# Turning attention's probability maps: TensorE products and a ScalarE copy, or VectorE blocks and moves by SyncE

**Trace summary.** The page is one execution under the profiler, slowest core; times in us unless marked ns, Lnnn a source line. Parts: engine busy times, 40 slices in busy tenths (PEclk is TensorE's granted clock), DMA queues, the critical chain, the costliest instruction groups (busy, mean ns, idle before and its releaser), DMA issues.

```text
span 1907.0 us, 26885 instructions
## 1 busy us (share of the span) xinstructions
PE 1898.0 (100%) x8654; PEld 1579.7 (83%) x8654; DVE 1409.7 (74%) x2296; ACT 1066.1 (56%) x1800; POOL 50.5 (3%) x54
## 2 busy tenths in 40 slices
PE   9999999999999999999999999999999999999998
PEld 7888888888888888888888888888888888888887
DVE  6666967777777777877766667777777777767665
ACT  7555545556555555556554557555555555555544
POOL 0000421000000000000000000000000000000000
PEclk9999999999999999999999999999999999999999
DMA  8846555665888778776665555677778777755653
GB/s 285 284 156 206 196 167 168 212 238 196 247 248 245 235 231 249 246 243 211 215 220 195 187 169 179 229 242 229 247 243 249 234 233 249 241 181 200 218 199 110
DMA packets 231984, 416.26 MB, mean 218 GB/s; under 512 B 13635, under 2 KB 54124, under 8 KB 231916
## 3 DMA queue, kind: packets, MB, share of 16 engines
q1 hardware_dynamic: 199804, 369.82, 59.5%
q10 hardware_dynamic: 32112, 45.55, 8.2%
HBM read 383.85 MB, written 24.13 MB: 214 GB/s over the span
## 4 chain that ended last, share of the span: by engine, by line
PE 98%; DVE 1%; ACT 0%; issue 0%; DMA 0%; DVEq 0%
PE ps L614 29%; PE ps L617 29%; PE ps L616 29%; PE ps L505 4%; PE ps L509 2%; PE ps L578 1%; DVE lo L1288 0%; PE ps L593 0%; PE ps L582 0%; PE ps L601 0%; PE ps L597 0%; PE ps L548 0%; PE ps L550 0%; PE ps L549 0%; PE ps L798 0%; PE ps L800 0%
## 5 line engine op out<-in xcount | busy, mean ns | idle before, releaser
L1288 DVE TENSOR_TENSOR lo<-raw,hi 128x512 fp32r<-128x512 f32 x1352 | 920.1, 696 | 461.0 <-ACT hi L867 449.2
L867 ACT ACTIVATE hi<-raw 128x512 fp32r<-128x512 f32 x1336 | 830.7, 629 | 764.5 <-PE ps L617 690.8
L614 PE MATMUL ps<-hi,h 128*128 128x512 f32 x1824 | 712.8, 391 | 0.3 <-DVE lo L1288 0.2
L617 PE MATMUL ps<-hi,h 128*128 128x512 f32 x1824 | 710.0, 389 | 0.0
L616 PE MATMUL ps<-lo,h 128*128 128x512 f32 x1824 | 709.8, 389 | 0.0
L617 PEld LDWEIGHTS ps<-hi,h 128*128 128x128 f32 x1824 | 342.3, 188 | 71.8
L614 PEld LDWEIGHTS ps<-hi,h 128*128 128x128 f32 x1824 | 342.4, 188 | 71.3 <-DVE lo L1288 1.1
L616 PEld LDWEIGHTS ps<-lo,h 128*128 128x128 f32 x1824 | 342.5, 188 | 70.1
L614 PE MATMUL ps<-hi,act 128*128 128x512 f32 x592 | 230.5, 389 | 0.0
L617 PE MATMUL ps<-hi,act 128*128 128x512 f32 x592 | 230.3, 389 | 0.0
L616 PE MATMUL ps<-lo,act 128*128 128x512 f32 x592 | 230.3, 389 | 0.0
(11 more groups left out here) (212 smaller groups left out, 1188.0 us busy)
## 6 DMA issues: line engine op xcount, KB each, us to landing
raw<-in_w_up SPq DMA_DIRECT2D x176, 1024.0 KB, 5.7
raw<-in_w_down SPq DMA_DIRECT2D x88, 1024.0 KB, 5.1
raw<-in_w_in SPq DMA_DIRECT2D x52, 1024.0 KB, 7.0
turned_rows<-sqt ACTq DMA_DIRECT2D x42, 512.0 KB, 5.9
sqacc<-turned_rows ACTq DMA_DIRECT2D x168, 128.0 KB, 6.0
raw<-in_w_out SPq DMA_DIRECT2D x16, 1024.0 KB, 7.4
raw<-in_w_in SPq DMA_DIRECT2D x16, 256.0 KB, 5.3
sqacc<-sqt SPq DMA_DIRECT2D x128, 32.0 KB, 1.8
```

The costliest lines, as they stand in the source:

```text
L614: pe.matmul(acc[:, t, :], xh, hi[:, kt, :], start=first and kt == 0, stop=False, skip_group_check=True)
L617: mm = pe.matmul(acc[:, t, :], xl, hi[:, kt, :], start=False, stop=last and kt == KT - 1, skip_group_check=True)
L867: a_.activation(out[:, kt, :], raw[:, slot, kt, :], ACT.Copy).then_inc(hi_done, 1)
L1288: ve.tensor_tensor(halves[1][:, kt, :], raw[:, slot, kt, :], halves[0][:, kt, :].bitcast(F32), ALU.subtract).then_inc(lo_done, 1)
```

**Starting point.**

| quantity | value |
|---|---|
| time, median of 3 (lowest to highest) | 1909.5 us (1909.44 to 1909.53) |
| span of the profiled execution | 1907.0 us |
| TensorE (PE) busy | 1898.0 us, 100% |
| VectorE (DVE) busy | 1409.7 us, 74% |
| ScalarE (ACT) busy | 1066.1 us, 56% |
| mean granted TensorE clock | 1.000 |
| mean DMA rate | 218 GB/s |

**Computes.**

```python
def diff_attention(q, k, v, rel_bias, lam, subln, lam_init):
    ...
        s = jnp.einsum('bmqd,bmkd->bmqk', qb, k) + jnp.moveaxis(bias, -1, 0).astype(jnp.float32)
        s = jnp.where(dist[None, None] >= 0, s, NEG_INF)
        p = jax.nn.softmax(s, axis=-1).reshape(B, H, 2, Q_BLOCK, S)
        a = p[:, :, 0] - lam * p[:, :, 1]
        return jnp.einsum('bhqk,bhkd->bhqd', a, v)
```

**Patch.** After VectorE has weighed the maps it transposes `am` in blocks of 32 x 32 into a new buffer, `am_blocks`. SyncE then moves the blocks between partitions with 16 transfers of 32 partitions x 96 elements into `amT`, before it issues the weights of unit `at+7`. The order of the columns that `flip` reversed is now reversed in the view that the attention product reads. The products with `flip`, the ScalarE copy and the load of `flip` are gone; `head_squares` no longer waits for that copy.

```diff
@@ -163,6 +163,7 @@
             dec = sb("dec", [P, 4, S], stack=mixer)
             sc = sb("sc", [P, 2, 384], stack=mixer)
             am = sb("am", [P, 384], stack=mixer)
+            am_blocks = sb("am_blocks", [P, 384], stack=mixer)
             amT = sb("amT", [P, 384], stack=mixer)
             sqo = sb("sqo", [P, 2, S], stack=mixer)
             sq_hi = sb("sq_hi", [P, S], F32R, stack=mixer)
@@ -172,7 +173,6 @@
             mt = sb("mt", [P, 2, S], stack=mixer)
             onehot = sb("onehot", [NB + 1, SPAN], stack=mixer)
             relb = sb("relb", [NB + 1, BD], stack=mixer)
-            flip = sb("flip", [P, P], stack=mixer)
             strip = sc[0:BD, 0, :]
             lamv = sb("lamv", [P, 4], stack=mixer)
             lamp = sb("lamp", [P, 4], stack=mixer)
@@ -183,7 +183,7 @@
             rden = sb("rden", [P, 4], stack=mixer)
         gate = bias
         CONSTS = [(relb[0:NB, :], rel_bias), (onehot[:, :], bucket_onehot), (lamv[:, :], lam),
-                  (ident[:, :], ident_in), (flip[:, :], flip_in), (sub[:, :], subln)]
+                  (ident[:, :], ident_in), (sub[:, :], subln)]
         TABLES = [(cos[:, :], rot_cos), (sin[:, :], rot_sin), (dec[:, :, :], decay), (pscale[:, :], pool_scale),
                   (pool_m[:, :, :], pool_matrix), (cw[:, :, :, :], conv)]
         N_CONST = len(CONSTS)
@@ -234,8 +234,8 @@
         inverted = sem("inverted")
         map1 = sem("map1")
         map2 = sem("map2")
-        turned = sem("turned")
-        turned_sb = sem("turned_sb")
+        am_turned = sem("am_turned")
+        am_there = [sem(f"am_there{i}") for i in range(4)]
         rotA = sem("rotA")
         rotated = sem("rotated")
         rscore_mm = sem("rscore_mm")
@@ -383,10 +383,23 @@
                                 sp.dma_start(quads_u[q * TURN:(q + 1) * TURN, b * S:(b + 1) * S],
                                              turned_u[b * TURN:(b + 1) * TURN, q * S:(q + 1) * S]).then_inc(quad_there[b], 16)
 
+            def move_maps(n):
+
+                for a, at in enumerate(ATTN_START):
+                    if n == at + 7:
+                        sp.wait_ge(am_turned, a + 1)
+                        if a:
+                            sp.wait_ge(head_mm, a)
+                        for q in range(4):
+                            for b in range(4):
+                                sp.dma_start(amT[q * TURN:(q + 1) * TURN, b * 96:(b + 1) * 96],
+                                             am_blocks[b * TURN:(b + 1) * TURN, q * 96:(q + 1) * 96]).then_inc(am_there[q], 16)
+
             win = tiles(w_in[0])
             for n in range(U_OUT):
                 c, kind = GROUPS[n // 4]
                 move_quads(n)
+                move_maps(n)
                 if kind == "f":
                     c += HALF * (n % 4 // 2)
                     sp.wait_ge(lo_done, KT * (n - 3))
@@ -649,30 +662,23 @@
                                    skip_group_check=True)
                 mm.then_inc(score_mm, 1)
 
-            def turn(a):
-
-                pe.wait_ge(map2, 2 * (a + 1))
-                if a:
-                    pe.wait_ge(ssq_kept, a)
-                for c in range(3):
-                    mm = pe.matmul(ps[:, 6, c * P:(c + 1) * P], am[:, c * P:(c + 1) * P], flip[:, :], start=c == 0,
-                                   stop=True, skip_group_check=True)
-                mm.then_inc(turned, 1)
-
             def attend(a):
 
-                pe.wait_ge(turned_sb, a + 1)
+                for q in range(4):
+                    pe.wait_ge(am_there[q], 64 * (a + 1))
                 pe.wait_ge(evacuated, 5 * (a // 2) + 5)
                 if a:
                     pe.wait_ge(head_kept, 2 * a)
                 v = vb[a // 2]
+
+                rows = amT[:, :].rearrange("p (b c s) -> p c b s", b=4, c=3)[:, :, ::-1, ::-1]
                 for t in range(2):
                     c = slice((a % 2) * HEAD_V + t * P, (a % 2) * HEAD_V + (t + 1) * P)
                     o = ps[:, 7, t * S:(t + 1) * S]
-                    pe.matmul(o[:, 0:P], v[:, 0, c], amT[:, 2 * P:3 * P], start=t == 0, stop=True,
+                    pe.matmul(o[:, 0:P], v[:, 0, c], rows[:, 2], start=t == 0, stop=True,
                               skip_group_check=True)
-                    pe.matmul(o[:, P:2 * P], v[:, 0, c], amT[:, 0:P], start=False, stop=False, skip_group_check=True)
-                    mm = pe.matmul(o[:, P:2 * P], v[:, 1, c], amT[:, P:2 * P], start=False, stop=True,
+                    pe.matmul(o[:, P:2 * P], v[:, 0, c], rows[:, 0], start=False, stop=False, skip_group_check=True)
+                    mm = pe.matmul(o[:, P:2 * P], v[:, 1, c], rows[:, 1], start=False, stop=True,
                                    skip_group_check=True)
                 mm.then_inc(head_mm, 1)
 
@@ -681,9 +687,7 @@
                 if n == 0:
                     pe.wait_ge(ones_rounded, 1)
                 pe.wait_ge(squares_lo, n + 1)
-                if n < 4:
-                    pe.wait_ge(turned_sb, n + 1)
-                else:
+                if n:
                     pe.wait_ge(ssq_kept, n)
                 pe.matmul(ps[:, 6, 0:S], ones_r[:, :], sq_hi[:, :], start=True, stop=False, skip_group_check=True)
                 pe.matmul(ps[:, 6, 0:S], ones_r[:, :], sq_lo[:, :], start=False, stop=True,
@@ -758,8 +762,6 @@
                 for a, at in enumerate(ATTN_START):
                     if n == at:
                         scores(a)
-                    if n == at + 2:
-                        turn(a)
                     if n == at + 3:
                         attend(a)
                 for r, at in enumerate(RET_START):
@@ -914,12 +916,6 @@
                         i = 2 * b + m
                         a_.activation(sc[:, m, cols], sc[:, m, cols], ACT.Exp, bias=negmx[:, i:i + 1],
                                       accum_out=den[:, i:i + 1]).then_inc(exped, 1)
-
-            def keep_turned(a):
-                sc_e.wait_ge(turned, a + 1)
-                if a:
-                    sc_e.wait_ge(head_mm, a)
-                a_.activation(amT[:, :], ps[:, 6, 0:384], ACT.Copy).then_inc(turned_sb, 1)
 
             def keep_head(n):
                 sc_e.wait_ge(head_mm, n + 1)
@@ -1032,8 +1028,6 @@
                     sc_e.dma_start(bias[:, :, :], bass.AP(scratch.tensor, 0, [[1, P], [SPAN, BD], [1, S]])
                                    ).then_inc(bias_in, 16)
                 for a, at in enumerate(ATTN_START):
-                    if n == at + 3:
-                        keep_turned(a)
                     if n == at + 4:
                         keep_head(a)
                 for r, at in enumerate(RET_START):
@@ -1411,13 +1405,22 @@
                 ve.tensor_scalar(rden[:, 1:4:2], rden[:, 1:4:2], lamv[:, 0:1], None, ALU.mult).then_inc(inverted, 1)
                 ve.wait_ge(inverted, 2 * a + 2)
                 if a:
-                    ve.wait_ge(turned, a)
+                    ve.wait_ge(am_turned, a)
                 for b, cols in enumerate((slice(0, S), slice(S, S + P))):
                     ve.tensor_scalar(am[:, cols], sc[:, 0, cols], rden[:, 2 * b:2 * b + 1], None, ALU.mult).then_inc(map1, 1)
                 ve.wait_ge(map1, 2 * a + 2)
                 for b, cols in enumerate((slice(0, S), slice(S, S + P))):
                     ve.scalar_tensor_tensor(am[:, cols], sc[:, 1, cols], rden[:, 2 * b + 1:2 * b + 2], am[:, cols],
                                             ALU.mult, ALU.add).then_inc(map2, 1)
+
+            def turn_maps(a):
+
+                ve.wait_ge(map2, 2 * (a + 1))
+                for q in range(4):
+                    if a:
+                        ve.wait_ge(am_there[q], 64 * a)
+                ve.transpose(am_blocks[:, :].rearrange("p (q c s) -> p q c s", q=4, c=3),
+                             am[:, :].rearrange("p (c q f) -> p q c f", c=3, q=4)).then_inc(am_turned, 1)
 
             def fold_head(n):
                 ve.wait_ge(head_kept, 2 * (n + 1))
@@ -1574,6 +1577,7 @@
                         softmax_front(a)
                     if n == at + 2:
                         softmax_back(a)
+                        turn_maps(a)
                     if n == at + 4:
                         fold_head(a)
                 for r, at in enumerate(RET_START):
```

**Forecast.** The prediction took TensorE to bound the kernel. Four waits of about 4.7 us make 19 us, less 2.6 us of removed products: plus 16.5, so 1926 us, range 1915 to 1936.

**Effect.** Run time went up by 1.3%.

The changed kernel takes 1935.07 us (median; 1934.15 to 1936.31), the kernel before 1909.51 us: 25.6 us more, a ratio of 1.0133 with a 95% interval of 1.0121 to 1.0144.

A forecast was written before the change was run, and what follows sets the result against it.

The forecast's parts named there:

- The mechanism: At each of four heads, SyncE issues 16 moves one after another and TensorE waits for them; slower by over 0.2%: chance 0.87.
- The wait: TensorE before each head's attention product: out of work at 95.7 us, data at 100.4, about 4.7 us a head, 19 in all.
- the block transpose: VectorE transposes 384 columns per head in an estimated 0.5 us, hidden because weight halves are ready over a microsecond ahead.
- the issue: SyncE issues 16 moves per head one after another, at 0.6 to 0.66 us each, ending near 98.6 us.
- the landing: Moved data arrive 1.8 us after issue, added behind the last issue's end: 100.4 us at the first head.
- strongest rival: Moves of 384 bytes a row issue in about 0.35 us; wait 0.4 us a head, 1908.5 us; no separate chance given.
- The saving: Six turning products per head leave TensorE, 0.6 to perhaps 0.7 us a head, 2.4 to 2.8 us over four heads.
- The weights issued late: Weights that SyncE issues behind the moves have several units of slack, so no cost was added.
- The clock: A clock falling in TensorE's idle gaps at the heads could add a few microseconds, left outside the sum.

**Why the prediction was right, and what it left out of its sum.**

**The main cause.** The forecast was 1926 us, in a range of 1915 to 1936, by a sum of four waits of TensorE for the moved maps less the products saved. The measured 1935.1 lies in the range by only 0.9 us, and no working led to that upper bound, so that part is luck. The mechanism was right; a term that the sum left out is as large as half the waits. The changed kernel is 25.6 us slower (1909.5 to 1935.1) because TensorE, which bounds this kernel, must now wait at each of the four heads for 16 moves that SyncE issues one after another. They take 10.0 us of issue, and a move lands 1.8 us after its issue begins, in a place where TensorE has about 7 us of other work. With every move left in place, but TensorE reading a tile that needed none of them, the kernel took 1906.8 us: all of the loss is that wait and what follows from it.

**The wait.** The prediction said 4.7 us a head, 19 in all. The trace has 4.50, 4.33, 4.58 and 4.72 of idle time, in all 18.1; counted as the prediction counted, from the moment at which the next product would have started (0.23 us after the last) to the first attention product, it is 18.8. Its terms held one by one: the block transpose was put at 0.5 us and took 0.58, hidden behind the lead that VectorE has over TensorE; the issue was put at 0.6 to 0.66 us a move and took 10.03 / 16 = 0.63; the landing was 1.8. The prediction added the landing behind the end of the last issue, but it counts from its start (98.76 us, with the data there at 100.54 and the product at 100.78), so it priced this path some 0.4 us too long. The price could be read from the moves that the kernel before already made for its other projections, although those move 32 KB each and these 12 KB: with a quarter of the bytes in each move, 16 moves still took 10.01 us. This also rules out the prediction's strongest rival, by which small moves issue in 0.35 us each and the changed kernel comes out 1 us ahead.

**The saving.** It was put at 2.4 to 2.8 us for the products with `flip`. The kernel whose TensorE waits for no move is 3.1 us faster than the one before by the times (1909.85 to 1906.79; its interval of 0.9976 to 0.9995 allows 1 to 4.6 us), 2.6 by the spans. The term stands.

**The weights issued late.** SyncE issues the weights behind the moves, up to 7.7 us later than before. The prediction gave them several units of slack, and they cost nothing measurable: in the kernel at 1906.8 us SyncE issues them behind the moves as well (98.84 us at the first head, against 99.39).

**The clock: the step that was mis-sized.** The sum came to plus 16.5 us and the measured change is plus 25.6. With the measured wait and saving the sum would be 18.8 less 3.1, plus 15.7; what is missing, about 10 us, is the term that the prediction named but left at "a few microseconds" outside the sum. TensorE's granted clock was 1.00 before each gap and 0.50 behind it, that is 1.2 in place of 2.4 GHz, and it stayed there for a few microseconds of work: at the first head the stretch from the attention products to the next weight product took 4.78 us instead of 2.57. At the second head one weight product still followed another after 0.43 us instead of 0.23 at 132.0 us, 5 us after work came back at 126.75. When the gaps were filled with 80 useless products of 0.23 us the clock stayed at 1.00 and the time fell from 1935.1 to 1926.2 us, so the clock costs at least those 8.9 us. From the other side, the traces add up: from the first attention product until the products have their old pace again, the changed kernel needs 2.1, 2.7, 2.1 and 2.5 us more at the four heads than the kernel with filled gaps, 9.4 in all; with 18.8 of waiting that makes 28.2, and 1935.1 less 1906.8 is 28.3. The reversed, strided view that the attention product now reads isn't it: without the gap the same view gave 275 ns a product, in place of 421.

The Trainium skill, in "TensorE: Matmul & The Clock Gate", section "HAM oscillation — how this bites in real kernels", says that waits for DMA between groups of products make the clock fall back to half each time; the four gaps here, each followed by a clock of 0.50, agree.

**What the traces told of the two halves.** Serial issue is the cause of the gap where it stands alone: with eight moves given to GpSimd, two of four heads had no wait, and the kernel took 1919.9 us. At the other two SyncE's own earlier moves and loads of 1 MB came first, the moves landed later (a median of 5.3 us), and TensorE waited 8.2 us. The Trainium skill, in "DMA: Bandwidth & Descriptors", section "Issuing engines are not separate DMA queues", says that issuing from several engines saves only the time on the sequencer, "which is usually small relative to the DMA itself". Here it isn't small: 10.0 us of issue stand against 1.8 of landing for these small moves, and dividing the issue over two engines saved 15.2 us.

**What to carry to other kernels.**

Price a set of small moves by their number, at what the same engine's moves already show per issue, and put the sum beside the time until the first reader: 15 x 0.63 + 1.8 us, about 11, did not fit into 7. In this kernel, bound by TensorE, a gap cost its own length and the half clock behind it: 18.8 us of gaps cost 9 to 10 us more, half as much again, so take such a term into the sum from the start. Work taken off TensorE is worth little (0.6 to 0.8 us a head here) if what replaces it lengthens the path to TensorE's next product.

**What the runs showed of the hardware.**

- The issue time of a move between partitions did not depend on its size here: 0.59 us (median, SyncE) for 32 partitions of 24 or 96 columns, and for the moves of 256 columns that the kernel before already made. GpSimd needed 0.50 us (median) for the same move.
- Useless products made the kernel faster: 80 of them on TensorE took 8.9 us off the time, by holding the clock at 1.00.
- Small moves landed late in a stretch with large loads: in 1.8 us (median) in the changed kernel, in 5.3 us at the second head of the kernel with divided moves, where four loads of 1 MB were issued between 109.5 and 117 us. That the loads are the cause was not tested apart.
- The clock did not always fall inside a gap: in the kernel with moves of 24 columns the first products behind a gap of 4.43 us still ran at 1.00 (275 ns), and 0.8 us later they ran at 0.50 (421 ns).
